# The experts of a mixture layer: up weights in column halves of 896 with 3.5 KB rows, and a token gather that writes rows and transposes them

### What does this kernel compute?

```python
def swiglu(h, w1, w3, w2):
    return (jax.nn.silu(h @ w1) * (h @ w3)) @ w2

def moe_swiglu(h, router_w, router_b, w1, w3, w2):
    logits = (h @ router_w + router_b).astype(jnp.float32)
    top_v, top_i = lax.top_k(logits, TOP_K)
    p = jax.nn.softmax(top_v, axis=-1)
    combine = jnp.sum(jax.nn.one_hot(top_i, N_EXPERTS, dtype=jnp.float32) * p[..., None], axis=-2)
    out = combine[..., 0:1].astype(h.dtype) * swiglu(h, w1[0], w3[0], w2[0])
    for e in range(1, N_EXPERTS):
        out = out + combine[..., e:e + 1].astype(h.dtype) * swiglu(h, w1[e], w3[e], w2[e])
    return out
```

### What does the change do?

The up weights of an expert now come as 16 units: 4 of w1 and 4 of w3 for columns 0 to 895, then the same for columns 896 to 1791. A unit holds 256 weight rows of 896 columns, each half 128 rows, so a row of a load is 3.5 KB where it was 1 KB. A product of 896 columns fills two PSUM banks, with matmuls of 512 and 384 columns. SiLU, the multiplication and the transposition of the hidden values run twice for each expert on 896 columns, where they ran 7 times on 256. The first two down units hold one chunk of 128 rows each, the other six two chunks: 24 units in all. There is a fourth `eraw` buffer, and a load waits for `elo` of unit u - 4. In the gather, `gat` becomes the stationary operand, hi and lo tokens are summed in PSUM as rows (8 matmuls of 512 columns for the 32 of 128), ScalarE copies them to `grow`, 8 transposes turn them, ScalarE writes `ghi`, and VectorE writes `glo`, which ScalarE wrote before.

```diff
-UPS = DFE // UC
-DOWNS = EXP_CHUNKS // 2
-GU = 2 * UPS + DOWNS
+UPN = DFE // 2
+UPB = UPN - 512
+UPC = UPN // P
+UPQ = 4
+UPU = 4 * UPQ
+DOWN_ROWS = ((0, 1), (1, 2)) + tuple((2 * j, 2 * j + 2) for j in range(1, 7))
+GU = UPU + len(DOWN_ROWS)
...
 RING = 3
-assert GU % RING == 0 and UNIT == 2 * D
+RAW_RING = 4
+assert GU % RING == 0 and GU % RAW_RING == 0 and UNIT == 2 * D
...
+def half_size(u):
+    return UPN if u < UPU else (DOWN_ROWS[u - UPU][1] - DOWN_ROWS[u - UPU][0]) * D // 2
...
+        eraw = [at(f"eraw{s}", [P, UNIT], F32, x) for s, x in enumerate((base, base + 4 * UNIT, base + 8 * UNIT, region + 24 * UNIT))]
...
-        eup = at("eup", [P, 2, UC], F32, hregion + 8 * DFE + 8 * D)
...
+        eup = at("eup", [P, UPN], F32, hregion + 8 * DFE + 8 * D)
...
-                            at_zero = u in (0, 1, 2 * UPS)
-                            if (not first or u >= RING) and not (at_zero and k):
-                                sp.wait_ge(elo_ready, e * (2 * GU) + (2 * (u - RING) + (2 if at_zero else k + 1)))
-                            if u < 2 * UPS:
-                                dst = eraw[:, u % RING].rearrange("p (c n) -> p c n", c=KC)
-                                col, c = (u // 2) * UC, half * (KC // 2)
...
+                            alike = same_halves(u, RAW_RING)
+                            if (not first or u >= RAW_RING) and (alike or not k):
+                                sp.wait_ge(elo_ready, e * (2 * GU) + (2 * (u - RAW_RING) + (k + 1 if alike else 2)))
+                            dst = eraw[u % RAW_RING][:, half_of(u, half)]
+                            if up:
+                                col = u // (2 * UPQ) * UPN
+                                part = src[:, 2 * (u % UPQ) + half, col:col + UPN]
                             else:
...
+                                a, b = DOWN_ROWS[u - UPU]
+                                part = src[:, a + half, :] if b - a == 2 else src[:, a, half * D // 2:(half + 1) * D // 2]
+                            sp.dma_start(dst, part).then_inc(eraw_landed[u % RAW_RING][half], 16)
...
-                    def gather(half, n):
-                        if half == 0:
-                            pe.wait_ge(gat_ready, n + 1)
-                        if half == 1:
-                            pe.wait_ge(gathered_placed, n * 2 + 1)
-                        part = (tokhi, toklo)[half]
+                    def gather_rows(n):
+                        pe.wait_ge(gat_ready, n + 1)
+                        for h in range(2):
+                            cols = slice(h * 512, (h + 1) * 512)
+                            for k, part in enumerate((tokhi, toklo)):
+                                for b in range(LBLK):
+                                    last = mm(psB[:, h, :], gat[:, b, :], part[:, b, cols], k + b == 0, k + b == LBLK)
+                        last.then_inc(gathered, 1)
+                        for b in range(LBLK):
+                            w_ = rout[:, 0, b, ds(n, 1)] if not isinstance(n, int) else rout[:, 0, b, n:n + 1]
+                            last = mm(psA[:, 1, 511:512], gat[:, b, :].bitcast(F32), w_, b == 0, b == LBLK - 1)
+                        last.then_inc(cw_ready, 1)
+                    def turn_gathered(n):
+                        pe.wait_ge(gathered_placed, n * 2 + 1)
                         for c in range(KC):
-                            for b in range(LBLK):
-                                last = mm(psB[:, c // 4, (c % 4) * P:(c % 4 + 1) * P], part[:, b, c * P:(c + 1) * P],
-                                          gat[:, b, :], b == 0, b == LBLK - 1)
+                            last = nc.tensor.transpose(psB[:, c // 4, (c % 4) * P:(c % 4 + 1) * P], grow[:, c * P:(c + 1) * P], ident[:])
                         last.then_inc(gathered, 1)
-                        if half == 1:
-                            for b in range(LBLK):
-                                w_ = rout[:, 0, b, ds(n, 1)] if not isinstance(n, int) else rout[:, 0, b, n:n + 1]
-                                last = mm(psA[:, 3, 0:1], gat[:, b, :].bitcast(F32), w_, b == 0, b == LBLK - 1)
-                            last.then_inc(cw_ready, 1)
                     def scatter(half, n):
...
-                        pe.wait_ge(eup_ready, e * UPS + (i + 1))
-                        if not (isinstance(e, int) and e == 0 and i == 0):
-                            pe.wait_ge(eupT_lo_ready, e * UPS + i)
-                        for y in range(2):
-                            last = nc.tensor.transpose(psA[:, 2, y * P:(y + 1) * P], eup[:, i % 2, y * P:(y + 1) * P], ident[:])
+                        pe.wait_ge(eup_ready, e * 2 + (i + 1))
+                        for y in range(UPC):
+                            last = nc.tensor.transpose(psA[:, 2 + y // 4, (y % 4) * P:(y % 4 + 1) * P], eup[:, y * P:(y + 1) * P], ident[:])
...
                         pe.wait_ge(gathered_placed, e * 2 + 2)
-                        for u in range(2 * UPS):
-                            i, which = divmod(u, 2)
+                        pe.wait_ge(glo_ready, e + 1)
+                        for u in range(UPU):
+                            i, (which, q) = u // (2 * UPQ), divmod(u % (2 * UPQ), UPQ)
                             arrived3(e, u)
-                            if not (first and i == 0):
-                                pe.wait_ge(eup_ready if which else eup_silu, e * UPS + i)
-                            for k in range(KC):
-                                last = mm3(psA[:, which, 0:UC], (ghi[:, k, :], glo[:, k, :]),
-                                           (ehi[:, u % RING, k * UC:(k + 1) * UC], elo[:, u % RING, k * UC:(k + 1) * UC]),
-                                           k == 0, k == KC - 1)
+                            if u == 0:
+                                pe.wait_ge(cw_placed, e + 1)
+                            if q == 0 and not (first and i == 0):
+                                pe.wait_ge(eupT_lo_ready if which else eup_silu, e * 2 + i)
+                            for h in range(2):
+                                k = 2 * q + h
+                                for part, cols in enumerate((512, UPB)):
+                                    at_ = h * UPN + part * 512
+                                    last = mm3(psA[:, 2 * which + part, 0:cols], (ghi[:, k, :], glo[:, k, :]),
+                                               (ehi[:, u % RING, at_:at_ + cols], elo[:, u % RING, at_:at_ + cols]),
+                                               k == 0, k == KC - 1)
                             last.then_inc(ew_used, 1)
-                            if which and i:
-                                turn_up(e, i - 1)
+                            if u == 2 * UPQ:
+                                turn_up(e, 0)
...
-                        for j in range(DOWNS):
-                            u = 2 * UPS + j
+                        for j, (a, b) in enumerate(DOWN_ROWS):
...
-                            pe.wait_ge(eupT_lo_ready, e * UPS + (j + 1))
+                            pe.wait_ge(eupT_lo_ready, e * 2 + (1 if b <= UPC else 2))
...
-                            for y in range(2):
+                            for y in range(b - a):
...
                             if j == 1:
-                                turn_up(e, UPS - 1)
-                            if j in (1, 2) and not final:
-                                if j == 1 and not first:
+                                turn_up(e, 1)
+                            if j == 1 and not final:
+                                if not first:
                                     pe.wait_ge(scattered_added, e * 2)
-                                gather(j - 1, e + 1)
+                                gather_rows(e + 1)
+                            if j == 2 and not final:
+                                turn_gathered(e + 1)
...
                     def place_up(e, i):
-                        act.wait_ge(eup_turned, e * UPS + (i + 1))
-                        f(eupT_hi[:, 2 * i:2 * i + 2, :].rearrange("p c n -> p (c n)"), psA[:, 2, 0:2 * P], ACT.Copy).then_inc(eupT_hi_ready, 1)
-                    def place_gathered(half, n):
-                        act.wait_ge(gathered, n * 2 + (half + 1))
-                        f((ghi, glo)[half][:].rearrange("p c n -> p (c n)"), psB[:, 0:2, :].rearrange("p a n -> p (a n)"),
+                        act.wait_ge(eup_turned, e * 2 + (i + 1))
+                        f(eupT_hi[:, UPC * i:UPC * (i + 1), :].rearrange("p c n -> p (c n)"),
+                          psA[:, 2:4, :].rearrange("p a n -> p (a n)")[:, 0:UPN], ACT.Copy).then_inc(eupT_hi_ready, 1)
+                    def place_gathered(k, n):
+                        act.wait_ge(gathered, n * 2 + (k + 1))
+                        f((grow[:], ghi[:].rearrange("p c n -> p (c n)"))[k], psB[:, 0:2, :].rearrange("p a n -> p (a n)"),
                           ACT.Copy).then_inc(gathered_placed, 1)
...
```

(127 more changed lines are left out.)

24 lines of the change are left out of this document (12 added, 12 removed).

### What did one profiled run look like?

The page is one execution under the profiler, slowest core; times in us unless marked ns, Lnnn a source line. Parts: engine busy times, 40 slices in busy tenths (PEclk is TensorE's granted clock), DMA queues, the critical chain, the costliest instruction groups (busy, mean ns, idle before and its releaser), DMA issues.

```text
span 1817.2 us, 29111 instructions
## 1 busy us (share of the span) xinstructions
PE 1736.2 (96%) x11162; PEld 1519.9 (84%) x11162; DVE 1081.4 (60%) x1479; ACT 841.0 (46%) x1137; POOL 24.9 (1%) x47
## 2 busy tenths in 40 slices
PE   6899899999989999999989899997999999999997
PEld 4888678888878877787778789997999999999996
DVE  2646546344544343434356556755888988888886
ACT  3513553222243331223243354335777777777773
POOL 0000000000000000000000000000000000000000
PEclk7899999999989999999989999996999999999998
DMA  8555202333315326432647305544999999999994
GB/s 305 195 213 181 76 1 93 95 106 101 93 47 150 104 69 227 146 105 66 221 143 236 113 16 168 165 123 140 318 323 324 347 320 319 339 330 320 338 333 155
DMA packets 288280, 339.23 MB, mean 187 GB/s; under 512 B 12960, under 2 KB 266424, under 8 KB 282048
## 3 DMA queue, kind: packets, MB, share of 16 engines
q1 hardware_dynamic: 280496, 295.24, 50.4%
q0 software_dynamic: 5920, 42.47, 6.3%
q10 hardware_dynamic: 1776, 0.27, 0.1%
HBM read 336.89 MB, written 1.05 MB: 186 GB/s over the span
## 4 chain that ended last, share of the span: by engine, by line
PE 91%; DVE 4%; ACT 3%; issue 1%; DMA 0%; SPq 0%; DVEq 0%; ACTq 0%
PE psA L572 67%; PE psB L572 21%; PE psB L702 1%; DVE wlo L1453 1%; ACT whi L1156 1%; PE psA L1043 1%; ACT L1156 0%; DVE tmp L1453 0%; DMA xrows<-ctx 0%; DVE hf L1550 0%; PE psA L622 0%; PE psB L655 0%; ACT expT L1156 0%; DVE mix L1453 0%; SPq L400 0%
## 5 line engine op out<-in xcount | busy, mean ns | idle before, releaser
L1156 ACT ACTIVATE whi<-raw 128x1024 fp32r<-128x1024 f32 x212 | 213.0, 1052 | 621.7 <-PE psA L572 564.6
L1453 DVE TENSOR_TENSOR wlo<-raw,whi 128x1024 fp32r<-128x1024 f32 x212 | 250.1, 1222 | 381.5 <-ACT whi L1156 380.7
L1453 DVE TENSOR_TENSOR elo<-eraw,ehi 128x1024 fp32r<-128x1024 f32 x336 | 398.6, 1222 | 76.9 <-ACT ehi L1156 75.8
L1156 ACT ACTIVATE ehi<-eraw 128x1024 fp32r<-128x1024 f32 x336 | 341.9, 1054 | 109.4 <-PE psB L572 66.3
L572 PE MATMUL psA<-hhi,whi 128*128 128x512 f32 (+1 forms) x864 | 311.1, 360 | 4.9 <-DVE hlo L1566 2.9
L572 PE MATMUL psA<-hlo,whi 128*128 128x512 f32 (+1 forms) x864 | 310.0, 359 | 0.0
L572 PE MATMUL psA<-hhi,wlo 128*128 128x512 f32 (+1 forms) x864 | 309.9, 359 | 0.0
L572 PE MATMUL psA<-ehi,ghi 128*128 128x256 f32 x896 | 257.5, 287 | 0.4 <-ACT glo L1156 0.4
L572 PE MATMUL psA<-ehi,glo 128*128 128x256 f32 x896 | 254.0, 283 | 0.0
L572 PE MATMUL psA<-elo,ghi 128*128 128x256 f32 x896 | 254.0, 283 | 0.0
L572 PEld LDWEIGHTS psA<-hhi,whi 128*128 128x128 f32 x864 | 163.9, 190 | 29.9 <-issue 3.2
(11 more groups left out here) (246 smaller groups left out, 2481.2 us busy)
## 6 DMA issues: line engine op xcount, KB each, us to landing
eraw<-moe_w SPq DMA_DIRECT2D x336, 512.0 KB, 5.3
raw<-w_in SPq DMA_DIRECT2D x104, 512.0 KB, 4.8
raw<-ffn_w SPq DMA_DIRECT2D x60, 512.0 KB, 4.8
modmix<-w_mod POOLq DMA_DIRECT2D x24, 1024.0 KB, 6.3
modffn<-w_mod POOLq DMA_DIRECT2D x16, 1024.0 KB, 6.3
modfirst<-w_mod SPq DMA_DIRECT2D x8, 1024.0 KB, 16.7
raw<-w_branch SPq DMA_DIRECT2D x16, 512.0 KB, 4.3
raw<-w_out SPq DMA_DIRECT2D x16, 512.0 KB, 4.3
```

Source lines behind the costliest of these rows:

```text
L1156: return nc.scalar.activation(out, in_, func, **k)
L1453: return V.tensor_tensor(out, a, b, op)
```

### How long did it take before?

| what | before |
|---|---|
| time, median of 3 runs | 1819.38 us (1817.94 to 1822.32) |
| the profiled execution | 1819.06 us, span 1817.2 us |
| PE (TensorE matmul) busy | 1736.2 us, 96% |
| DVE (VectorE) busy | 1081.4 us, 60% |
| ACT (ScalarE) busy | 841.0 us, 46% |
| loads of expert weights | 336 of 512 KB, 1229.5 to 1785.7 us |
| chain that ended last | PE 91%, DVE 4%, ACT 3% |

### Faster or slower?

Run time went down by 0.61%.

The kernel takes 1807.20 us (median of 5 runs, 1805.51 to 1811.64) where it took 1819.38 (also of 5 runs): 12.2 us less. The ratio is 0.9939, 95% interval 0.9923 to 0.9955. The profiled execution took 1811.64 us, span 1809.8 us.

The account below looks back on a forecast made before the run. TensorE was taken to bound the expert stage; 2.0 us (up part) plus 1.3 us (gather) saved for each of 8 experts, 26 us, less 6 us allowed for waits, gave 1799 us, range 1790 to 1812 us.

Parts of the forecast that it names:

- What sets the time: Expert stage: TensorE bounds it, busy for 66.40 of 66.40 us per expert; a matmul's price is the distance between starts.
- The up part: Up matmuls of each expert: 336 of 256 columns become 96 of 512 and 96 of 384, 40.3 to 38.3 us.
- the line: Matmul price by columns: 0.12 us for 256, 0.2265 for 512 over longer rows, about 0.013 fixed, so about 0.173 for 384.
- The gather: Gather of each expert: 32 matmuls (3.6 us) become 8 of 512 columns and 8 transposes (1.8 + 0.5 us), 1.3 us less.
- The cost of larger pieces: VectorE's 0.9 us pieces before the small down units, where scatter and gather wait for its additions: 0.8 us per expert allowed.
- The loads: Up part's weight loads: must give 14.7 MB in 38.3 us, 383 GB/s; longer rows and the fourth buffer should suffice.

### Why was the prediction right in direction and put the gain too high?

**What sets the time: right.** The prediction held that TensorE alone bounds the expert stage, and that each matmul costs the distance to the next start. The main cause of the 12.2 us is that TensorE, busy from end to end in this stage, does less: the same product in 192 long matmuls where it took 336 of 256 columns, and a shorter gather. One expert went from 66.91 to 65.53 us, 1.38 us less, and the stage of eight became about 10.5 us shorter. With nearly all weight traffic taken away (24 GB/s for 336) an expert still took 65.54 us; with the old gather put back it took 66.40 us and the kernel 1813.67 us. The forecast was 1799 us, 20 us less, with a range of 1790 to 1812; 1807.20 us lies inside it, but what came is 60% of the forecast gain. The two gains of the sum were put too high, and the allowance against them was a little too large.

**The up part: the largest miss.** It was to fall by 2.0 us per expert, from 40.3 to 38.3, since each matmul was given a fixed price of 0.013 us beside its columns and 144 of them went. It fell by 1.43, from 40.69 to 39.26. The prices came from steady stretches of 256 and of 512 columns, with 384 on a straight line between them. Before the change the real part was 0.4 us dearer than 336 x 0.12 = 40.3 us, since 5 turnings of hidden values lay inside it and each made the next matmul take 0.20 us in place of 0.12; only one such place is left there. So merging itself brought 40.3 - 39.2 = 1.1 us, 0.008 us for each matmul less. A unit of 12 matmuls takes 2.450 us after the change where the line gives 2.40: 16 units, 0.8 us per expert. It isn't contention with the loads, for it stayed without them, nor with the splits, for in the steady end of the down part 512 columns take 0.2267 us with VectorE as busy as in the up part (89%). Equal halves of 448 + 448 columns won back a quarter: the part took 39.05 us, and a matmul 0.203 us where the line gives 0.200. And the price of what was merged is no constant: with 72 matmuls more and all else the same the part took only 39.48 us, 0.003 us for each. The excess begins with the change of length: the first three matmuls of 512 columns of an expert, which follow others of 512, stand 0.227 us apart, and from the first 384 on those of 512 take 0.232 in mean; in the down part it takes about ten matmuls after another length until they are back at 0.227. So a price read from long steady rows was used for a row that changes length after every third. What in the engine does this, and why 448 columns alone also lie above the line, stays open.

The Trainium skill, TensorE: Matmul & The Clock Gate, section Back-to-back issue gap, gives N / 2.4 + 2.5 ns for the isolated distance at full clock, by estimate 109 ns for 256 columns and 216 ns for 512, and for a stream of loads and matmuls a measured 131 ns at 512. This case's traces have 120 and 227 ns in such streams, 11 ns above the isolated distances, and the measurement decides. The Trainium skill, TensorE: Matmul & The Clock Gate, section LDWEIGHTS (loading the stationary operand), puts the load of a stationary operand at its columns / 1.2, by estimate 107 ns for 128. The old gather's matmuls of 128 columns stand mostly 109 to 115 ns apart and the transposes of 128 columns 109, which fits rows bound by that load.

**The gather: right in kind, 0.4 us too good.** It was to save 1.3 us per expert. The traces have 3.97 us before and 3.08 us after with slot weights and turning, 0.89 us less, and putting the old one back cost 0.87. The misread price is the transpose: it was put at 0.065 us, half the distance behind a pair, when the starts in a row of eight are 0.109 us apart. Eight cost 0.79 us to the next start and 0.09 us more on the matmul behind, for the forecast 0.5; behind the pair, too, the next matmul had carried the rest.

**The cost of larger pieces: right in kind, 0.2 us too large.** The prediction allowed 0.8 us per expert for waits on VectorE. Both waits came: the gather starts 0.34 us late, as it waits for VectorE's second addition into `moe`, and the second half of the scatter costs 0.24 us more, as it waits for the first addition. That is 0.6 us. A piece of 896 columns took VectorE 1.09 us, where the prediction had 0.9. The table of start distances shows 0.94 us more (0.76 on the transposes of hidden values, 0.18 on down and scatter matmuls), because it books the rest elsewhere: before the change 0.08 us behind each of five pairs of transposes, 0.4 us in all, stood in the distances of the up matmuls. VectorE stayed near 58 us per expert (58.48), as forecast, and did not set the pace.

By the table the sum is 1.43 + 0.89 - 0.94 = 1.38 us per expert. With each cost put where it arises it is about 1.1 + 0.9 - 0.6 = 1.4 us, where 2.0 + 1.3 - 0.8 = 2.5 us stood.

**The loads: right, with little to spare.** The prediction said that longer rows and the fourth buffer should suffice. They do: ScalarE waits 0.2 us in five experts for loads. The fourth buffer isn't spare: with three, the same kernel took 1816.41 us, 9.2 us more. Then ScalarE waited 37.2 us for loads in five experts, with the DMA engines at 0.90 in the slowest expert. Landing and both splits take 7.0 us in a chain, and three of the faster units last 7.35 us, which leaves next to nothing for waits; before the change it was 7.6 us in 8.6. That this margin is the reason is argued from these figures. So the change without its fourth buffer would have kept 3 of its 12 us. What the 3.5 KB rows are worth by themselves wasn't tried.

### What carries over to other kernels?

Where TensorE is busy without gaps, sum the distances between starts by kind over whole periods of the loop, and take each price from a row built like the one to come, in length and in its changes of shape: the pair of transposes showed 0.13 us to the next start, and 0.08 us more stood in the distance of the next matmul. A faster consumer shortens the time that a ring of buffers covers; compare the chain from issue through landing and conversion with units in the ring times the new time per unit, not bandwidth alone. And merging matmuls paid less here than the line through two lengths said (1.1 us for 2.0), so treat such a line as an upper bound of the gain.

### What did the runs show of the hardware?

- Start distances at full clock, each load of a stationary operand included: 0.120 us for 256 columns, 0.203 for 448, 0.2042 as the mean of 512 and 384 in turn, 0.2267 for 512 in long rows, 0.109 for a transpose in a row of seven or eight.
- The distance behind the last of a row of transposes is 0.03 us, and the matmul behind them takes 0.08 to 0.09 us more than its kind.
- A change of length disturbs the distances: 512 columns take 0.227 to 0.234 us in mean for about ten matmuls behind another length, then 0.226 or 0.227.
- A DMA share near 1 need not mean a bound. The up part before the change stood at 1.07 with 358 GB/s while TensorE had no gap, and the slices of the kernel after reach 407 GB/s while the share stays at 0.92 over an expert. Here are its 40 slices from 1330 to 1670 us, DMA share in tenths above and GB/s below:

```profile
DMA  9999799699997988999879789996997999979979
GB/s 328 350 377 406 238 398 373 225 364 335 374 354 267 405 298 282 369 343 400 316 270 399 299 307 354 343 407 241 367 400 249 330 355 371 387 238 387 337 251 392
```
